# Moving convolution taps out of attention and reordering the output projection

## What was changed

Each of the eight head units keeps one tap; the other 18 come after the last attention work of VectorE. The projection's order of chunks (half, part) becomes (0,2) (0,3) (0,0) (1,2) (1,3) (1,0) (0,1) (1,1). The first three chunks of half 0 are closed and added into the residual (`mixed(-1, t)`); the convolution's part of that half is made later as a product of its own and added then. The two sums over channels move into the third and fourth chunk. The router's small loads move ahead of the fourth chunk's weights, and the router's preparation ahead of `mixed(0, t)`. The semaphores `ya_in` are replaced by `tile_moved`, with the counts raised accordingly.

```diff
-    WO_PART = (2, 3, 0, 1)
+    WO_ORDER = ((0, 2), (0, 3), (0, 0), (1, 2), (1, 3), (1, 0), (0, 1), (1, 1))
+    def wo_bank(i, t):
+        return (2 + t) if i < 3 else (4, 5, 6, 4, 5)[t] if i == 6 else (7 + t) % 8
+    def wait_wo_used(eng, i):
+        if i in (2, 6):
+            eng.wait_ge(mo_ps, TT if i == 2 else 2 * TT)
+        else:
+            eng.wait_ge(wo_used, (1, 2, 0, 3, 4, 5)[i])
...
 # TensorE
-        pe.wait_ge(conv_made, 4)
-        over_channels(pair(0, CY), csum).then_inc(sums_ps, 1)
...
         for i in range(N_WO):
-            n, cc = i // 4, WO_PART[i % 4]
-            if i == 1:
-                pe.wait_ge(csq_made, 5)
-                over_channels(pair(0, CY), csq[:, 0, :]).then_inc(sums_ps, 1)
+            n, cc = WO_ORDER[i]
             if i == 2:
                 pe.wait_ge(am_lo, 6)
-            if i == 3:
+            if i == 6:
                 pe.wait_ge(cmix_lo, 4)
+                pe.wait_ge(x2_part, 5)
+                pe.wait_ge(wrc_step, 1)
+                pe.matmul(bank(6, 0, 40), ones[:, :], shs..., start=True, stop=True).then_inc(wrc_step, 1)
             pe.wait_ge(wo_lo, i + 1)
             for t in range(TT):
+                if i == 2 and t == 2:
+                    pe.wait_ge(conv_made, 4)
+                    over_channels(pair(0, CY), csum).then_inc(sums_ps, 1)
+                if i == 3 and t == 1:
+                    pe.wait_ge(mean_read, 1)
+                if i == 3 and t == 2:
+                    pe.wait_ge(x2_part, 4)
+                    pe.wait_ge(csq_made, 5)
+                    over_channels(pair(2, CY), csq[:, 0, :]).then_inc(sums_ps, 1)
+                if i == 6 and t == 2:
+                    pe.wait_ge(wrc_step, 3)
+                if i == 6 and t >= 3:
+                    pe.wait_ge(x2_made, t - 2)
...
 # ScalarE
         wo_split(1)
+        attn_hi(4)
+        attn_hi(5)
+        wo_split(2)
+        wo_split(3)
         for blk in range(4):
             act.wait_ge(mean_read, blk + 1)
             act.activation(csq[:, blk, :], cy[:, blk, :], ACT.Square).then_inc(csq_made, 1)
-        attn_hi(4)
-        attn_hi(5)
-        wo_split(2)
+        wo_split(4)
...
         for blk in range(4):
             silu(blk)
+        wo_split(5)
         act.wait_ge(silu_z, 8)
...
 # VectorE
-            conv(min(len(taps), 4 if u in (1, 3) else 3))
+            if u < HEADS:
+                conv(1)
         normal(3)
-
+        inverse(4, 0)
+        inverse(4, 1)
+        normal(4)
+        attn_lo(3)
+        inverse(5, 0)
+        inverse(5, 1)
+        normal(5)
+        attn_lo(4)
+        attn_lo(5)
+        conv(len(taps))
+
+        dve.wait_ge(g1_in, 32)
+        mixed(-1, 0)
+        mixed(-1, 1)
         dve.wait_ge(sums_ps, 1)
...
+        mixed(-1, 2)
         for blk in range(1, 4):
             dve.wait_ge(csq_made, blk + 1)
             ins = dve.tensor_tensor(csq[:, 0, :], csq[:, 0, :], csq[:, blk, :], ADD)
+        mixed(-1, 3)
+        mixed(-1, 4)
...
-        for t in range(TT):
-            mixed(0, t)
         dve.wait_ge(rt_in, 80)
...
+        for t in range(TT):
+            mixed(0, t)
```

More of the change, by code:

```diff
@@ L268, in build @@
     rd_made, cn_made, am_hi, am_lo = sems("rd_made cn_made am_hi am_lo")
-    wo_hi, wo_lo, wo_used, mo_ps, x2_made = sems(
-        "wo_hi wo_lo wo_used mo_ps x2_made")
+    wo_hi, wo_lo, wo_used, mo_ps, x2_made, x2_part = sems(
+        "wo_hi wo_lo wo_used mo_ps x2_made x2_part")
     h2_gain, h2_made, x2T_ps, x2T_made, lg_ps, wrc_step = sems("h2_gain h2_made x2T_ps x2T_made lg_ps wrc_step")
@@ L279, in build @@
         "g_hi u_hi gu_split dh_made dl_made xt_ps xt_hi xt_lo gu_ps sg_made ht_ps ht_hi ht_lo dn_ps ys_made idxc_made")
-    ya_in = [sem(f"ya_in{t}") for t in range(TT)]
     ya_scaled, x3_made, yo_made = sems("ya_scaled x3_made yo_made")
@@ L408, in w_out_chunk @@
         def w_out_chunk(i):
-            n, cc, s = i // 4, WO_PART[i % 4], WO_SLOT[i % 4]
+            (n, cc), s = WO_ORDER[i], WO_SLOT[i % 4]
             if i == NRAW:
-                sp.wait_ge(wo_used, 1)
+                wait_wo_used(sp, 0)
             elif i > NRAW:
@@ L459, in _ @@
             sp.dma_start(g1t[:, cnd, :], row[cnd, 0].partition_broadcast(P)).then_inc(g1_in, 16)
+        sp.dma_start(wr[:, :, 0:4], router_group_w[0].rearrange("(k p) n -> p k n", p=P)).then_inc(rt_in, 16)
+        sp.dma_start(wr[:, :, 4:20], router_expert_w[0].rearrange("(k p) n -> p k n", p=P)).then_inc(rt_in, 16)
+        sp.dma_start(rt[:, :], rt_d[:, 0:N_RT]).then_inc(rt_in, 16)
+        sp.dma_start(rbias[:, 0:4], router_group_b[0].partition_broadcast(P)).then_inc(rt_in, 16)
+        sp.dma_start(rbias[:, 4:20], router_expert_b[0].partition_broadcast(P)).then_inc(rt_in, 16)
         sp.wait_ge(am_lo, 6)
-        w_out_chunk(3)
-        w_out_chunk(4)
-        w_out_chunk(5)
+        for i in range(3, N_WO):
+            w_out_chunk(i)
         sp.wait_ge(cmix_lo, 4)
@@ L468, in _ @@
         sp.dma_start(fint[:, :], final_norm.partition_broadcast(P)).then_inc(tiles_in, 16)
[L469 to L477, removed]
+        sp.wait_ge(mo_ps, 3 * TT)
         sp.dma_start(iota[:, :], rt_d[:, N_RT:N_RT + P]).then_inc(iota_in, 16)
@@ L521, in _ @@
             for a, y in ((0, ya), (1, yb)):
-                sp.dma_start(y[t][:, :], y_rows[a * TOK + t * P:a * TOK + (t + 1) * P, :]).then_inc(ya_in[t], 16)
+                sp.dma_start(y[t][:, :], y_rows[a * TOK + t * P:a * TOK + (t + 1) * P, :]).then_inc(tile_moved[t], 16)
         for t in range(TT):
@@ L527, in _ @@
         for t in range(TT):
-            sp.wait_ge(tile_moved[t], 48)
+            sp.wait_ge(tile_moved[t], 80)
         sp.wait_ge(rows_sent, 64)
@@ L800, in _ @@
         for i in range(N_WO):
-            n, cc = i // 4, WO_PART[i % 4]
-            if i == 1:
-                pe.wait_ge(csq_made, 5)
-                over_channels(pair(0, CY), csq[:, 0, :]).then_inc(sums_ps, 1)
+            n, cc = WO_ORDER[i]
             if i == 2:
                 pe.wait_ge(am_lo, 6)
-            if i == 3:
+            if i == 6:
                 pe.wait_ge(cmix_lo, 4)
+                pe.wait_ge(x2_part, 5)
+                pe.wait_ge(wrc_step, 1)
+                pe.matmul(bank(6, 0, 40), ones[:, :], shs[:, :, :].rearrange("p c n -> p (c n)"), start=True, stop=True).then_inc(wrc_step, 1)
             pe.wait_ge(wo_lo, i + 1)
@@ L811, in _ @@
             for t in range(TT):
-                if n and i % 4 == 0 and t >= 3:
-                    pe.wait_ge(x2_made, t - 2)
                 if i == 0 and t == 4:
                     pe.wait_ge(cx_made, UNITS - 1)
+                if i == 2 and t == 2:
[11 more added lines that the diff above has]
+                    pe.wait_ge(x2_made, t - 2)
                 tok = slice(t * P, (t + 1) * P)
@@ L818, in _ @@
                     m = mixrow(4 * cc + kk)
-                    mm = split_mm(bank((2 + 5 * n + t) % 8), m[:, 0, tok], m[:, 1, tok], hi[:, kk, :], lo[:, kk, :], i % 4 == 0 and kk == 0, i % 4 == 3 and kk == 3)
-                if i % 4 == 3:
+                    mm = split_mm(bank(wo_bank(i, t)), m[:, 0, tok], m[:, 1, tok], hi[:, kk, :], lo[:, kk, :], i in (0, 3, 6) and kk == 0, i in (2, 6, 7) and kk == 3)
+                if i in (2, 6, 7):
                     mm.then_inc(mo_ps, 1)
@@ L825, in _ @@
                     rows_T(1)
-            if i % 4 < 3:
+            if i not in (2, 6, 7):
                 mm.then_inc(wo_used, 1)
-            if i == 5:
-                pe.wait_ge(wrc_step, 1)
-                pe.matmul(bank(5, 0, 40), ones[:, :], shs[:, :, :].rearrange("p c n -> p (c n)"), start=True, stop=True).then_inc(wrc_step, 1)
         for t in range(2, TT):
@@ L1135, in wo_split @@
             if i >= 3:
[L1136 to L1140, removed]
+                wait_wo_used(act, i - 2)
             act.activation(w_hi[i % 2][:, :], raw[WO_SLOT[i % 4]][:, :], ACT.Copy).then_inc(wo_hi, 1)
@@ L1186, in logits_out @@
             act.activation(lgT[:, a * P:b * P], pair(1)[:, a * P:b * P], ACT.Copy).then_inc(x2T_made, 1)
-        for i in range(3, 6):
-            wo_split(i)
+        wo_split(6)
+        wo_split(7)
         for t in range(TT):
             square(0, t)
-        wo_split(6)
-        wo_split(7)
         for t in range(3):
@@ L1287, in scale_first @@
         def scale_first(t):
-            act.wait_ge(ya_in[t], 32)
+            act.wait_ge(tile_moved[t], 64)
             act.activation(ya[t][:, :], ya[t][:, :], ACT.Copy, scale=gates[:, 0, t:t + 1]).then_inc(ya_scaled, 1)
@@ L1688, in _, with mixed @@
                 attn_lo(e)
-            conv(min(len(taps), 4 if u in (1, 3) else 3))
+            if u < HEADS:
+                conv(1)
         normal(3)
+        inverse(4, 0)
[8 more added lines that the diff above has]
+        conv(len(taps))
+        def mixed(n, t):
+            dve.wait_ge(mo_ps, TT * (n + 1) + t + 1)
+            half = slice(max(n, 0) * 512, (max(n, 0) + 1) * 512)
```

(21 more changed lines are left out.)

## What the kernel has to compute

```python
def conformer_conv(u2, w, b, ln_g, ln_b):
    a, gate = jnp.split(u2, 2, axis=-1)
    u = a * jax.nn.sigmoid(gate)
    y = lax.conv_general_dilated(u, w[:, None, :], ...)   # 31 taps, depthwise, 512 channels
    yf = y + b
    mu = jnp.mean(yf, axis=-1, keepdims=True)
    var = jnp.mean(jnp.square(yf - mu), axis=-1, keepdims=True)
    return jax.nn.silu((yf - mu) * lax.rsqrt(var + EPS) * ln_g + ln_b)

def parallel_mixer(h, l, p, ctx_k, ctx_v, rope):
    proj = h @ p['w_in'][l]
    q, k, v, conv_in, pool_in, four_in = jnp.split(proj, [o1, o2, o3, o4, o5], axis=-1)
    ...
    attn = gqa_attention(q, keys, vals)
    conv = conformer_conv(conv_in, ...)
    pool = multi_scale_pool(pool_in, ...)
    four = fourier_mix(four_in)
    return jnp.concatenate([attn, conv, pool, four], axis=-1) @ p['w_out'][l], k, v

# in trunk
x = x + g1 * mix
hffn = rms_norm(x, p['norm_ffn'][l]) * (1 + sc2) + sh2
x = x + g2 * hier_moe(hffn, l, p)
```

## Where the time went without the edit

| | |
|---|---|
| median of three runs | 705.51 us |
| span of the profiled execution | 703.9 us |
| PE busy | 607.1 us, 86% |
| DVE busy | 532.2 us, 76% |
| ACT busy | 336.6 us, 48% |
| POOL busy | 140.8 us, 20% |

### One profiled run, no edit

How to read it: one execution, slowest core, us unless ns; L and a number is a source line. 1 busy time by engine, 2 the same in 40 slices (tenths; PEclk the granted TensorE clock), 3 DMA queues, 4 the chain that set the end, 5 groups by cost and what they waited for, 6 DMA issues and landing times.

```text
span 703.9 us, 8280 instructions
## 1 busy us (share of the span) xinstructions
PE 607.1 (86%) x3212; PEld 484.9 (69%) x3212; DVE 532.2 (76%) x670; ACT 336.6 (48%) x449; POOL 140.8 (20%) x96
## 2 busy tenths in 40 slices
PE   0889999999999979999999999934999999999540
PEld 0369778899887656556678888824888887878430
DVE  1583599999999776998964520698999988888487
ACT  5143124331113644566645311363588887777542
POOL 0002000005994000000222342011132312222300
PEclk9889999999999979999999999975999999999965
DMA  7963855565002100000334500098799999997663
GB/s 293 411 254 118 324 180 180 182 201 196 29 1 86 60 1 0 0 1 1 121 139 164 157 1 1 0 356 289 286 391 396 381 367 356 380 348 278 230 276 149
DMA packets 44190, 133.44 MB, mean 190 GB/s; under 512 B 9328, under 2 KB 18132, under 8 KB 36472
## 3 DMA queue, kind: packets, MB, share of 16 engines
q1 hardware_dynamic: 36552, 121.49, 46.1%
q0 software_dynamic: 5184, 10.50, 3.9%
q10 hardware_dynamic: 2416, 0.92, 0.5%
HBM read 126.96 MB, written 14.32 MB: 201 GB/s over the span
## 4 chain that ended last, share of the span: by engine, by line
PE 46%; DVE 30%; DMA 16%; ACT 2%; issue 2%; SPq 1%; POOL 0%; ACTq 0%; DVEq 0%; POOLq 0%
DVE cy L1492 10%; DMA m_raw<-in_moe_w_down_dram 10%; PE ps L577 7%; PE ps L579 7%; PE ps L578 7%; DMA raw<-in_w_ada_dram 4%; PE ps L877 2%; PE ps L880 2%; PE ps L879 2%; PE ps L741 2%; DVE w_lo L1450 2%; PE ps L559 2%; DMA yb<-y_rows 1%; PE ps L867 1%; DVE dn L1634 1%
## 5 line engine op out<-in xcount | busy, mean ns | idle before, releaser
L1492 DVE SCALAR_TENSOR_TENSOR cy<-cu,tapw,cy 128x655 f32<-128x655 f32 x120 | 114.7, 956 | 3.5
L1910 DVE TENSOR_TENSOR gu_lo<-m_raw,gu_hi 128x2048 fp32r<-128x2048 f32 x36 | 82.2, 2289 | 9.3 <-ACT gu_hi L1212 7.8
L1212 ACT ACTIVATE gu_hi<-m_raw 128x2048 fp32r<-128x2048 f32 x36 | 68.9, 1918 | 19.0 <-DMA m_raw<-in_moe_w_gate_dram 10.0
L877 PE MATMUL ps<-gu_hi,xt_h 128*128 128x512 f32 x144 | 60.0, 416 | 7.6 <-DVE gu_lo L1910 7.6
L1363 POOL TENSOR_TENSOR w_lo<-raw,w_hi 128x2048 fp32r<-128x2048 f32 x7 | 32.7, 4676 | 165.6 <-ACT w_hi L1141 165.6
L879 PEld LDWEIGHTS ps<-gu_lo,xt_h 128*128 128x128 f32 x288 | 55.8, 194 | 12.5
L880 PE MATMUL ps<-gu_hi,xt_l 128*128 128x512 f32 x144 | 58.1, 404 | 0.0
L879 PE MATMUL ps<-gu_lo,xt_h 128*128 128x256 f32 x288 | 57.9, 283 | 0.0
L577 PE MATMUL ps<-w_hi,mix 128*128 128x512 f32 x140 | 54.9, 392 | 0.0
L579 PE MATMUL ps<-w_hi,mix 128*128 128x512 f32 x140 | 54.5, 389 | 0.0
L578 PE MATMUL ps<-w_lo,mix 128*128 128x512 f32 x140 | 54.5, 389 | 0.0
(11 more groups left out here) (358 smaller groups left out, 1456.8 us busy)
## 6 DMA issues: line engine op xcount, KB each, us to landing
raw<-in_w_ada_dram SPq DMA_DIRECT2D x24, 1024.0 KB, 7.1
m_raw<-in_moe_w_gate_dram SPq DMA_DIRECT2D x18, 1024.0 KB, 9.9
m_raw<-in_moe_w_up_dram SPq DMA_DIRECT2D x18, 1024.0 KB, 13.2
m_raw<-in_moe_w_down_dram SPq DMA_DIRECT2D x18, 1024.0 KB, 15.0
raw<-in_w_in_dram SPq DMA_DIRECT2D x11, 1024.0 KB, 7.1
raw<-in_w_out_dram SPq DMA_DIRECT2D x8, 1024.0 KB, 5.5
h_rows<-h2k SPq DMA_DIRECT2D x5, 512.0 KB, 11.1
ya<-y_rows SPq DMA_DIRECT2D x5, 512.0 KB, 7.6
```

The costliest lines, as they stand in the source:

```text
L877: pe.matmul(out, xt_h[q][:, k, :], gu_hi[q][:, k, :], start=(k == 0), stop=False)
L1212: act.activation(gu_hi[q][:, :, u * FF:(u + 1) * FF], m_raw[3 * s + u][:, :].rearrange("p (k n) -> p k n", k=KB), ACT.Copy).then_inc((g_hi ...
L1492: ins = dve.scalar_tensor_tensor(out=cy[:, blk, :], in0=cu[:, blk, i:i + CY], scalar=w, in1=cy[:, blk, :], op0=MUL, op1=ADD)
L1910: dve.tensor_tensor(gu_lo[s][u][:, :, :], m_raw[3 * s + u][:, :].rearrange("p (k n) -> p k n", k=KB), gu_hi[q][:, :, u * FF:(u + 1) * FF]. ...
```

## Timing with the edit

The kernel needs nearly the same time, 0.47% more.

The changed kernel takes 707.99 us (median of 13 runs, 705.76 to 711.71), the kernel before 705.37 us (median of 13 runs, 702.3 to 708.28). The ratio is 1.0047, 95% interval 1.0025 to 1.0069: a little slower, where 699.0 us was forecast.

The account below looks back on a forecast made before the run. VectorE and TensorE were taken to alternate as attention's limit, with TensorE gapless from there to the expert stage. Savings of 5.5 + 1.45 = 7 us, less 0.5 us for small waits, gave 699.0 us, range 695.0 to 703.5.

Parts of the forecast that it names:

- The step on attention: Attention's long units: leaving one tap of four brings VectorE's 11.55 us to about 8.8 us, ending attention some 5.5 us sooner.
- The step on the projection: Output projection: attention's leftovers (about 9 us) plus taps and sums (about 19 us) just fit before the third chunk, some 32 us.
- The step on the early wait: Output projection, between the first two chunks: TensorE's wait of 1.45 us before the squares' sum goes.
- The late chain: Projection, variance to last SiLU (14.5 us): starting near 385, sixth split at 400, chunk wanted near 407; 0.5 us taken back.
- The way to the other side: Projection: stretched taps and stuck sixth split give TensorE two waits of 4 to 5 us; 708 us; slower over 0.5%: 0.04.

## Looking back

### Why the prediction was wrong

The forecast was 699.0 us, 6 to 7 us faster; measured were 707.99 us against 705.37 us, ratio 1.0047 (1.0025 to 1.0069), slower.

**The main cause.** The 18 convolution taps that left attention ran beside GpSimd's subtractions for the projection's weights, and VectorE stood still while GpSimd worked. Two taps took 5.13 and 5.10 us in place of 0.91, a multiplication ahead of them 3.05 us in place of 0.42. TensorE waited 4.1 us for the channel sum behind the taps and then ran at the 1.2 GHz level, granted clock 0.50, for nearly 5 us. With GpSimd's subtractions of the second to fourth chunk cut to 8 columns (ScalarE filled in a copy, so these low parts were not computed), the 18 taps took 16.82 us, the wait was gone, the projection was 6.70 us shorter and the kernel took 702.69 us, 0.9944 of before. With the taps put back into attention and the rest of the change kept, the projection was 6.73 us shorter and the kernel took 704.39 us, a ratio of 0.9973 to the kernel before, which is not clear of no change (0.9939 to 1.0007).

**The step on attention: four taps in a long unit take 3.71 us, leaving one brings the unit from 11.55 to about 8.8 us, in all 5.5 us.** This failed. A long unit is one head of attention in which VectorE also inverts the softmax denominators of an earlier head pair. The trace before showed VectorE without a gap in it, and the forecast took that for a unit bound by VectorE's amount of work. It is bound by a chain: TensorE's product of the previous head, ScalarE's copy of the denominators, two reciprocals of 1.7 us with row maxima between them, the last row maxima, and the rows of maxima that TensorE waits for. The taps mostly filled the time in which that chain was still with TensorE and ScalarE. Without them VectorE idles there (1.31 and 1.10 us) and the unit takes 11.21 us. The kernel before with the 18 taps left out altogether gained 1.60 us in attention; the pair of kernels that differ in the taps' place alone, 1.62 us. With the reciprocals cut to 8 columns the long unit fell to 8.85 us, and a long and a short unit together from 19.31 to 17.71 us, and TensorE's two waits of 1 us for the rows of maxima were gone. Before, the two took 20.27 us. So with both cut nearly the whole forecast gain was there, 5.0 us in attention beside the 1.01 us of the channel sum that moved out of it (71.42 - 1.01 - 65.41), and most of it came with the shorter reciprocals, 3.19 us against the 1.6 us of the taps. What shorter reciprocals would give with the taps left in place was not run.

**The step on the projection: attention's leftovers (about 9 us) and the taps with their sums (about 19 us) fit into the 32 us before the sum is asked for.** This failed by its size. The projection's first matmul was at 336.95 us, TensorE was ready for the sum at 369.99 us (374.10 - 4.11), 33.0 us later, and the taps and their sum were done only at 374.05 us (373.20 + 0.85), 37.1 us later. The taps were costed at 0.93 us, which is what they take alone; the trace of before already had the warning, a VectorE addition of the layer norm (L1696) of 5.25 us from 347.78, beside a GpSimd subtraction from 347.35 to 352.34. With GpSimd's subtractions cut, the sum was ready at 367.35 us (366.51 + 0.84), 26.1 us after its first matmul at 341.27, and TensorE did not wait. The budget of 28 us was right, and 11 us of collision broke it.

The Trainium skill's page "SBUF — State Buffer", section "Who interferes with whom", says that a VectorE instruction with two inputs in SBUF and a GpSimd instruction that reads SBUF exclude each other for a whole instruction, and that the one issued first goes on. The trace agrees: the taps and the multiplication, with two inputs in SBUF, ended just after GpSimd did, while two reciprocals with one input, 1.76 us from 342.28 beside a subtraction that ran from 342.23 to 346.84, kept their length (1.76 us also for the two from 339.54, without that neighbour). The two subtractions that began while a tap was still running took 4.77 and 4.89 us, against 4.60 and 4.59 us with the taps back in attention.

**The half clock.** The forecast had no term for it. Of the 6.7 us, 4.1 us are the wait. Behind it the channel sum's four matmuls took 2.55 us, against 1.26 us for the four of the second channel sum at full clock, and six projection matmuls came 0.43 us apart and not 0.23 us: 1.3 + 6 x 0.2 = 2.5 us. The kernel with the reciprocals cut, which waited 4.1 us as well, showed the same stretch at 0.50. The wait of 1.45 us in the kernel before left the clock at 1.00.

**The step on the early wait: 1.45 us before the squares' sum goes.** This held. With the new order and the taps back in attention the projection is 0.48 us shorter than before, which is the wait gone and the first sum's 1.0 us come in.

**The late chain: ScalarE's split of the sixth chunk's weights stands behind the convolution's SiLUs and is ready with about no slack, for which 0.5 us was taken back.** No wait came of it. The chain ran later than forecast, with the split at 406.11 us where 400 was forecast, but TensorE was later too: the low half was ready at 412.71 us (408.09 + 4.62) and TensorE began the chunk at 414.14 us. TensorE's only wait in the changed kernel's projection is the one of 4.1 us.

**The way to the other side.** The forecast had named a rival that comes to 708 us: taps stretched by GpSimd's splits, and the sixth split stuck, give two new waits of 4 to 5 us, which eat the gain of 7 us. Its first half was the true cause, while the chance of a gain over 0.5% had been put at 0.86. That the time came out at just these 708 us is luck: one wait of 4.1 us with its half clock took 6.6 us, the second wait did not come, and attention gave only 1.6 us to set against it.

### What to carry to other kernels

Before elementwise work is moved to a "free" stretch, look at what GpSimd does in that stretch: a VectorE instruction with two inputs in SBUF that takes 0.9 us alone can take longer than GpSimd's own (5.13 beside 4.77 us), and one slow row of the same kind in the trace before is enough warning. A gapless engine in a repeating unit is not proof that its amount of work sets the unit; follow what the last instruction of the unit waited for, since filler work may only be hiding a wait on another engine. A new wait of TensorE is priced with the stretch at half clock that can follow it: behind 4.1 us idle it cost 2.5 us more, behind 1.45 us nothing.

### What the hardware showed that was not expected

A wait of 4.1 us cost TensorE 6.6 us in all: the granted clock went from 1.00 to 0.50 during the idle stretch and stayed there for nearly 5 us of work, in two kernels alike, while an idle stretch of 1.45 us had no such effect.

A single VectorE instruction stood still for up to 4.2 us (5.13 us in place of 0.91) beside a GpSimd instruction of 4.77 us. Eleven microseconds of VectorE's time went so in this stretch: 4.2 + 4.2 + 2.6.

A reciprocal of 256 columns on VectorE took 1.74 us, while a multiplication of 512 columns took 0.68 us. Two such reciprocals in a row of dependent steps held attention's long unit at 11.2 us.
